# Hybrid attention layer on eight cores: three of the last stage's weight loads issued between the last gate loads

**Trace summary.** How to read it: one execution, slowest core, us unless ns; L and a number is a source line. 1 busy time by engine, 2 the same in 40 slices (tenths; PEclk the granted TensorE clock), 3 DMA queues, 4 the chain that set the end, 5 groups by cost and what they waited for, 6 DMA issues and landing times. The chain is left out here.

```text
span 709.7 us, 11416 instructions; the slowest of 8 cores (706.6 to 709.7 us)
## 1 busy us (share of the span) xinstructions
PE 667.1 (94%) x4504; PEld 629.3 (89%) x4504; DVE 506.6 (71%) x705; ACT 394.2 (56%) x601; POOL 101.2 (14%) x106
## 2 busy tenths in 40 slices
PE   3999898999999999999999999999998597999995
PEld 2999787999999999999999999999997476788874
DVE  3874878765756776585587658567768678998883
ACT  4663473564545546454554545555476756777771
POOL 1212131024014102301410330141020000000000
PEclk9999999999999999999999999999999798999999
DMA  8632431012302301320230032023048999999980
GB/s 244 215 121 58 151 91 60 31 31 72 108 1 77 103 31 31 87 93 1 78 102 31 30 102 77 2 80 100 1 149 256 335 321 346 343 334 346 337 286 30
DMA packets 23845, 93.90 MB, mean 132 GB/s; under 512 B 4576, under 2 KB 7648, under 8 KB 18160
## 3 DMA queue, kind: packets, MB, share of 16 engines
q1 hardware_dynamic: 23792, 93.17, 40.1%
HBM read 88.37 MB, written 0.52 MB: 125 GB/s over the span
## 5 line engine op out<-in xcount | busy, mean ns | idle before, releaser
L459 PE MATMUL banks<-w_lo,hn_hi 128*128 128x256 f32 (+1 forms) x520 | 147.8, 284 | 0.5 <-DVE w_lo L867 0.5
L461 PE MATMUL banks<-w_hi,hn_hi 128*128 128x256 f32 (+1 forms) x520 | 146.8, 282 | 0.0
L460 PE MATMUL banks<-w_hi,hn_lo 128*128 128x256 f32 (+1 forms) x520 | 146.5, 282 | 0.0
L438 PE MATMUL banks<-hn_hi,w_lo 128*128 128x344 f32 (+1 forms) x384 | 124.9, 325 | 1.2 <-DVE w_lo L867 1.2
L439 PE MATMUL banks<-hn_lo,w_hi 128*128 128x344 f32 (+1 forms) x384 | 123.3, 321 | 0.0
L440 PE MATMUL banks<-hn_hi,w_hi 128*128 128x344 f32 (+1 forms) x384 | 122.9, 320 | 0.0
L1449 DVE TENSOR_TENSOR f_lo<-wide_slots,f_hi 128x2048 fp32r<-128x2048 f32 x44 | 100.3, 2289 | 15.3 <-ACT f_hi L1383 14.6
L459 PEld LDWEIGHTS banks<-w_lo,hn_hi 128*128 128x128 f32 (+1 forms) x520 | 97.2, 187 | 1.2 <-issue 0.9
L461 PEld LDWEIGHTS banks<-w_hi,hn_hi 128*128 128x128 f32 (+1 forms) x520 | 97.3, 187 | 0.3
L460 PEld LDWEIGHTS banks<-w_hi,hn_lo 128*128 128x128 f32 (+1 forms) x520 | 97.4, 187 | 0.3
L1383 ACT ACTIVATE f_hi<-wide_slots 128x2048 fp32r<-128x2048 f32 x44 | 84.1, 1913 | 22.2 <-PE banks L1363 11.3
(11 more groups left out here) (181 smaller groups left out, 1344.1 us busy)
## 6 DMA issues: line engine op xcount, KB each, us to landing
wide_slots<-in_w_rows SPq DMA_DIRECT2D x44, 1024.0 KB, 18.8
w_raw<-in_w_units SPq DMA_DIRECT2D x58, 512.0 KB, 4.9
rope<-rope SPq DMA_DIRECT2D x64, 43.0 KB, 1.9
att<-in_x SPq DMA_DIRECT2D x4, 512.0 KB, 12.5
rope<-in_w_units SPq DMA_DIRECT2D x3, 512.0 KB, 4.8
mask<-in_w_units SPq DMA_DIRECT2D x3, 512.0 KB, 5.7
rope<-rope SPq DMA_DIRECT2D x32, 44.0 KB, 1.9
outs<-in_x SPq DMA_DIRECT2D x2, 512.0 KB, 14.8
```

The costliest lines, as they stand in the source:

```text
L438: pe.matmul(out, lo(slot, k, P), x_hi, start=(k == 0), stop=False)
L459: pe.matmul(out, x_hi, lo(slot, k % 4, 2 * P), start=(k == 0), stop=False)
L460: pe.matmul(out, x_lo, hi(slot, k % 4, 2 * P), start=False, stop=False)
L461: mm = pe.matmul(out, x_hi, hi(slot, k % 4, 2 * P), start=False, stop=(k == KT - 1))
```

**Starting point.**

| | before |
|---|---|
| median of 3 runs | 711.29 us (710.49 to 713.41) |
| the profiled execution | 711.49 us |
| its span, slowest core | 709.7 us (cores 706.6 to 709.7) |
| TensorE busy | 667.1 us (94%) |
| VectorE / ScalarE busy | 506.6 us / 394.2 us |
| granted clock, mean of a core | 0.986 to 0.990 of 2.4 GHz |
| DMA, mean over the span | 132 GB/s |
| DMA, 550 to 690 us of the span | 321 to 346 GB/s, engines 90% busy or more |

**Reference program.**

```python
hn = rmsnorm(h, norm_mix_g)
qa, ka, va, qb, kb, vb, ga, gb = jnp.split(hn @ w_in, split_idx, axis=-1)
...
ua = oa @ w_out_a
ub = ob @ w_out_b
merged = jax.nn.sigmoid(ga) * ua + jax.nn.sigmoid(gb) * ub
h = h + merged @ w_out
hm = rmsnorm(h, norm_mlp_g)
h = h + jnp.square(jax.nn.relu(hm @ w_up)) @ w_down
h = rmsnorm(h, norm_final_g)
```

**Modification.**

`WIDE_BEHIND` names three gate slots, numbers 10, 12 and 14 of 16. Behind the load of each of them SyncE now issues one wide load (0, 1 and 2). The wait for `v_done` moves to wide load 0. Wide loads 3 to 7 are issued behind the last gate load (number 15), as before. Nothing else differs: the transfers, their sizes, buffers and the waits of all other instructions are the same.

```diff
@@ -67,6 +67,7 @@
 WIDE = 4 * BANK
+WIDE_BEHIND = (FIRST_GATE + 10, FIRST_GATE + 12, FIRST_GATE + 14)
 RAW2, RING2 = 8, 4
@@ -363,12 +364,17 @@
                     load_w(first + 7)
                     load_w(first + 8)
+                def load_wide(n):
+                    if n == 0:
+                        sp.wait_ge(v_done, KEY_TILES * UNITS)
+                    sp.dma_start(wide_raw(n), a["w_rows"][n]).then_inc(wide_loaded[n], 16)
+
                 for n in range(FIRST_GATE + 3, N_SLOTS):
                     load_w(n)
-
-                sp.wait_ge(v_done, KEY_TILES * UNITS)
-                for n in range(RAW2):
-                    sp.dma_start(wide_raw(n), a["w_rows"][n]).then_inc(wide_loaded[n], 16)
+                    if n in WIDE_BEHIND:
+                        load_wide(WIDE_BEHIND.index(n))
+                for n in range(len(WIDE_BEHIND), RAW2):
+                    load_wide(n)
```

**Effect.** Change in run time: +0.39%.

The changed kernel takes 714.77 us, the kernel before 711.08 us beside it (medians of 7 runs each). Ratio of the changed kernel to the one before: 1.0039, 95% interval 1.0025 to 1.0054. The change made the kernel slightly slower on this chip, by 0.4%.

A forecast was written before the change was run, and what follows sets the result against it. The prediction took the last stage to be held by DMA engines and TensorE both; a gain of 0 to 1 us at the wait and perhaps 1 us of clock made about 1.5 us off: 709.8 us, range 706.8 to 714.0 us.

The forecast's parts named there:

- The DMA engines and TensorE both hold the last stage: Last stage: DMA full from 540 to near 690 us, TensorE nearly so from 590 us; TensorE waits 5.0 us early.
- Idle DMA time of 2.5 us is filled: 530 to 540 us: of 3.9 us idle DMA time, 2.5 us can be filled; wide loads end at most 2.5 us earlier.
- The last gate load lands 4 us later: Before the last stage: three wide loads ahead of the last gate load make it and the stage's start about 4 us later.
- discount: Last gate load: from 9.1 us of transfers, 2.5 us of filled idle time and already shared time were taken off.
- The 5.0 us wait takes up the delay: Early last stage: TensorE arrives 4 us later and waits 1 us or none, a gain of 0 to 1 us.
- about 1 us of clock comes back: 590 to 600 us: clock of 0.80 loses 2 us, of which perhaps 1 us returns once the wait is gone.
- The way to the other side: Gate loads share bandwidth worse, last stage starts 9 us later, end at 715.3 us; slower by over 0.5% had chance 0.15.

The follow-up runs named there:

- the late start alone: The kernel before, no load early, SyncE and ScalarE held at the last stage's start until wide load 4 landed: 712.5 to 713.6 us, ratio 0.9858.

**Why the prediction was wrong.**

The measured outcome, 0.4% slower (ratio 1.0039), comes from the gate loads. The three wide loads of 1 MB are issued ahead of the last gate load, from the same engine, and the loads land in the order of issue. The last gate load lands 9.2 us later (557.8 instead of 548.6 us), so the last stage starts 9.0 us later on the slowest core (565.45 instead of 556.42 us). The stage itself becomes 6.5 us shorter (146.75 instead of 153.3 us). 9.0 - 6.5 = 2.5 us, which is the difference of the spans, 712.2 and 709.7 us. That is the account for this chip. On another one, where the kernel before took 724 us, the changed kernel took 714 us as here and was 1.3% faster (ratio 0.9875): what differs between these two chips is the kernel before. The runs bear out both halves:

- With no load early, and the last stage merely held until a start of 560.8 to 563.9 us, it took 146.6 to 146.9 us on every core, as with the change, and the kernel came within 0.2% of the changed one on the same chip (quotient of their ratios 1.0017). The late start is the cost; the order of the transfers adds none that the runs can tell. The times of three runs each leave room for 0.4%, but no wait in the traces accounts for it.
- With the five wide loads behind the last gate load held back, it still landed at 557.7 us. The delay comes from what stands ahead of it: from its issue it took 7.0 us with no wide load ahead, 9.4 us with one and 16.0 us with three, in the mean of the eight cores.
- With two wide loads sent earlier still, at 524 to 529 us, one core started the last stage at 554.3 us and ended at 701.2 us. That kernel was 0.5% faster than the kernel before on its chip (ratio 0.995). The slowest core still started at 563.2 us; the stage took 146.6 to 147.7 us on every core.

Point by point:

1. *The DMA engines and TensorE both hold the last stage, and early in it TensorE waits 5.0 us behind one wide load.* Right in the early part, and that wait is gone: in the changed kernel no split waits for a wide load after the stage has begun, and TensorE's wait on `f_merged`, 5.0 us before, is 1.9 us in two pieces. Behind it the DMA engines were full (to 685 us; over 685 to 690 us their share was 0.70) but did not hold the stage: TensorE was busy all the time from 620 to 680 us already in the kernel before.
2. *Idle DMA time of 2.5 us is filled, so the stream of wide loads comes up to 2.5 us earlier.* Near in size, and not for that reason: wide load 8 lands at 581.1 us instead of 583.8 us, 2.7 us earlier, but 1.0 us of that is only that this core was 1.0 us ahead (gate load 10 issued at 533.65 instead of 534.62 us), and where the rest comes from was not taken apart. The idle time was not filled where it was looked for, as the DMA share of 530 to 540 us stayed at 0.60.
3. *The last gate load lands 4 us later.* This is the step that failed. It lands 9.2 us later (10.1 us more from its issue, 17.1 instead of 7.0 us). The prediction had the price of the three loads, 9.1 us, and then took off 2.5 us of filled idle time and a further 2.6 us for time already shared. Neither discount reached the last gate load. The first wide load in the changed kernel, by SyncE's queue (start), by the view of DMA issues (us to landing last), and the windows of that core:

```profile
534.02 0.43 SPq L370 DMA_DIRECT2D wide_slots<-in_w_rows  x1
```
```profile
wide_slots<-in_w_rows SPq DMA_DIRECT2D x1, 1024.0 KB, 9.3
```
```profile
534.00:537.00 3.00, 2.85 (x15) 2.48 (x16) 3.00 (x5) 1.85 (x3) 0.00 (x0) 1.00 0.29 86
...
535.50:536.00 0.50, 0.50 (x4) 0.41 (x3) 0.50 (x1) 0.50 (x2) 0.00 (x0) 1.00 0.00 0
536.00:536.50 0.50, 0.50 (x4) 0.41 (x3) 0.50 (x2) 0.50 (x1) 0.00 (x0) 1.00 0.83 172
...
540.00:546.00 6.00, 4.74 (x24) 3.67 (x22) 1.82 (x4) 1.87 (x3) 0.00 (x0) 1.00 0.99 292
```

   Issued at 534.0 us, the first wide load lands only at 543.3 us. For the first 2 us behind its issue nothing flows, and over 540 to 546 us the engines, full, move 292 GB/s, not the 347 GB/s by which 1 MB was priced. The idle time just behind an issue was not there to be filled by the load issued. The three loads, 3.15 MB, made the last gate load 10.1 us later from its issue: 311 GB/s, and no discount.
4. *The 5.0 us wait takes up the delay, and about 1 us of clock comes back.* The mechanism was right and its size too small: the stage gave back 6.5 us. Of this 3.1 us are the wait on `f_merged` (5.0 to 1.9 us, in two pieces):

```profile
PE banks L1342 <- DVE f_merged L1477: 1.9, 2, 1.3
```

   The clock gave back 3.1 us, not 1, in two places. Behind the wait, the nine matmuls from 590.29 to 594.20 us in the kernel before, at a granted clock of 0.51, the lower of its two levels, took 3.9 us and the same nine took 2.2 us later; the four transposes ahead of them took 0.7 and 0.4 us. And in both kernels the stage begins at the lower level, after a 7.2 us wait of TensorE for its first split; twelve matmuls ran at it before and seven after. The stretch of the same 23 matmuls, before and after (granted clock third from the end; a window also counts those that reach into it):

```profile
561.88:569.48 7.60, 7.60 (x24) 5.93 (x23) 7.57 (x5) 6.32 (x5) 0.00 (x0) 0.68 1.02 348
```
```profile
570.91:577.44 6.53, 6.53 (x25) 5.14 (x23) 6.50 (x5) 6.21 (x5) 0.00 (x0) 0.80 1.00 311
```

   That is 1.1 us, which the prediction did not have, and why the clock rose sooner there is open. The remaining 0.3 us was not taken apart. Whether a start only 4 us late would have been taken up whole was not run; with one wide load early it was not, as a core that started at 559.5 us took 154.3 us for the stage.
5. *The way to the other side*, a last stage 9 us late, 4 us beyond the wait and an end at 715.3 us: the 9 us came, and the median was 714.77 us. The price was not quite right: beyond what the stage gave back 2.5 us were left in the spans, not 4, and that 715.3 us is so near the measured median is in part luck. Its reason, bandwidth shared worse, was part of it (292 for 347 GB/s); the larger part is the place in the order of landing. This way was given too little weight. The sum that led to 4 us rested on a discount for which no row was shown, while the undiscounted 9.1 us was worked out from one.

So 709.8 us was forecast where 714.77 us came, above the upper bound of 714.0 us. The delay is not the same on all cores: four started the stage at 559.8 to 562.1 us and ended at 706.6 to 708.8 us, no later than the cores before. The other four started at 564.1 to 565.5 us and ended at 710.8 to 712.2 us, and the slowest core is the time.

**What to carry to other kernels.**

Here three transfers put ahead of another in one queue delayed it by their whole time, though the engines were idle 40% of the stretch where they were issued. So price such a transfer in full, with the bandwidth of the stretch where all cores load (here 292 to 311 GB/s), and take off idle time only where a row shows the engines idle after the data of the new transfer can flow (here 2 us behind its issue). Find for the stage behind it two numbers, its length when it waits for nothing (here 146.7 us) and its length now (153.3 us). Their difference is all of a late start that can be hidden. Then move the early transfer to where the queue is emptier, and not between the last loads that the stage ahead still needs: with two wide loads issued at 524 to 529 us the kernel was 0.5% faster than the one before. And compare on one chip: the kernel before took 711, 715.6 and 724 us on three.

**What the runs showed of the hardware.**

In this stretch, issued from SyncE alone, the loads landed in the order of their issue: in the changed kernel's slowest core wide load 1 at 549.6 us, the next two gate loads at 550.9 and 552.3 us, wide load 2 at 556.6 us and the last gate load at 557.8 us. That fits the Trainium skill, "DMA: Bandwidth & Descriptors", section "Queues, rings and completion order", which says that on each DMA engine descriptors are consumed in ring order; it adds that completion is not first in, first out in general where transfers use different numbers of engines, which no run here shows.

The cores do not share alike. Core 0 moved 438 GB/s over 534 to 537 us of the changed kernel and 307 GB/s over 540 to 546 us; core 1, the slowest, moved 86 and 292 GB/s. A head start of 1.8 us at the issue of gate load 10 (531.9 and 533.65 us) became 5.4 us at the start of the last stage (560.0 and 565.45 us). The same holds in each pair of neighbours (cores 0 and 1, 2 and 3, 4 and 5, 6 and 7): in the changed kernel one of the pair starts the stage 2.0 to 5.4 us ahead of the other, with two wide loads at 524 to 529 us 2.4 to 8.3 us, in the kernel before 1.3 to 2.4 us. So with early loads one core of a pair gains on the other, and the slowest core is the time. Why is open. (Each core's times count from its own first instruction.) Windows of core 0 of the changed kernel:

```profile
534.00:537.00 3.00, 3.00 (x17) 2.48 (x16) 3.00 (x4) 2.39 (x3) 0.00 (x0) 1.00 1.05 438
540.00:546.00 6.00, 5.55 (x30) 4.17 (x29) 3.11 (x4) 3.18 (x5) 0.00 (x0) 1.00 0.99 307
```

On one chip the granted clock of the kernel before stood at 0.81 from 600 to 700 us on six of eight cores, which is neither of the two levels of 1.2 and 2.4 GHz, and the kernel took 724 us there instead of 711. The changed kernel and the late start alone had 1.00 in the same windows on that chip and took 714.3 and 713.0 us, so that against this kernel before the change was 1.3% faster. The Trainium skill, "TensorE: Matmul & The Clock Gate", section "Seeing it yourself", describes a state of 13/16 of the clock, 81.2%, that a peak-current limit sets for a whole die. The 0.81 agrees with it; the extent does not, and here the measurement decides, since cores 2 and 3 kept 1.00 and 0.98 over 600 to 700 us beside cores 0 and 1 of the same die. Why only the kernel before met it, and only on that chip, is open.
